# Reordering the start, the first round and the seams of a one-core pool-RWKV7-AdaLN transformer layer

### Which function is being tuned?

```python
mod = (silu(c) @ w_ada + b_ada)
sh1, sc1, gt1, sh2, sc2, gt2 = split(mod, 6)
h = x * (1 + sc1) + sh1
p = h @ w_in
p_pool, p_rwkv, p_gate = split(p, ...)
y_pool = pool_branch(p_pool, pool_mix, pool_scale, w_pool_up)
y_rwkv = rwkv7_branch(p_rwkv, ...)      # token shift, decay and gate LoRAs, wkv7 recurrence in chunks of 64
g_pool, g_rwkv = split(sigmoid(p_gate), 2)
mixed = (g_pool * y_pool + g_rwkv * y_rwkv) @ w_out
x = layer_norm(ALPHA * x + (1 + gt1) * mixed, ln1_g, ln1_b)
h = x * (1 + sc2) + sh2
f = square(relu(h @ w_ff1)) @ w_ff2
x = layer_norm(ALPHA * x + (1 + gt2) * f, ln2_g, ln2_b)
```

### Which lines change?

- The 15 rows of the parameter table are issued two to a step instead of one, the first two weight chunks are issued between the last `w_ada` blocks, and the columns of the first section (sc1) are summed and the parameters taken by VectorE between the two sections instead of behind both; the second section's columns go to another bank.
- The first two products run side by side, six matmuls for each input tile as it becomes ready, and two of the turns of `x` lie between them.
- Round -1 has a table of pieces of its own (`FIRST_SLOTS`), and in every round the `gate` product stands ahead of `yT`.
- At the end of the rounds two weight chunks and the pool mixing weights are loaded earlier, and a `w_hi` rounding moves behind two scalings.
- In the first layer norm the centring of the next tile moves ahead of the sums; VectorE makes the first `h_lo` tile, and GpSimd makes one `w_lo` after the `h_lo` tiles instead of before.

```diff
--- before.py
+++ after.py
@@ -206,7 +206,7 @@
         QUADS = PAIRS // 2
         SLOTS = 27
         PE_ORDER = ["TB", "TK", "O", "BR0", "BR1", "lora0", "mod", "AT0", "AT1", "TV", "AD0", "AD1", "A2T", "norm0", "A4", "A4T",
-                    "D1", "KR0", "KR1", "A8T", "D2", "W0", "inv0", "bonus", "D", "lora1", "K", "HD0", "HD1", "yT", "norm1", "gate",
+                    "D1", "KR0", "KR1", "A8T", "D2", "W0", "inv0", "bonus", "D", "lora1", "K", "HD0", "HD1", "gate", "yT", "norm1",
                     "inv1", "V1", "K2", "TT", "AP0", "AP1", "MR0", "MR1", "N", "OI", "S1", "S2", "S3", "S4", "S5", "S6"]
         BY_ACT = ["TB", "TK", "LT0", "LT1", "TV", "A2T", "A4T", "D1", "D2", "W0", "D", "K", "HD0", "HD1", "V1", "TT", "AP0", "N", "OI"]
         BY_DVE = ["BR0", "BR1", "AT0", "AT1", "AD0", "AD1", "A2I", "A4", "A4I", "KR0", "KR1", "A8T", "KI", "K2", "AP1", "MR0", "MR1",
@@ -335,10 +335,12 @@
 
         PER_SLOT = [1, 1, 1, 2, 2, 1, 1, 2, 1, 1, 1, 2, 1, 1, 0, 2, 1, 3, 3, 1, 2, 1, 1, 1, 1, 1, 1]
         LAST_SLOTS = [2, 2, 2, 1, 1, 1, 1, 1, 1] + [0] * 18
+        FIRST_SLOTS = [0, 3, 0, 3, 0, 0, 3, 0, 3, 0, 0, 0, 3, 6, 0, 3, 0, 3, 3, 3, 3, 0, 0, 0, 0, 0, 0]
+        assert sum(FIRST_SLOTS) == 36
         assert sum(PER_SLOT) == 36 and len(PER_SLOT) == SLOTS
 
         def pieces_in(it, s):
-            return (LAST_SLOTS if it == QUADS else PER_SLOT)[s]
+            return (LAST_SLOTS if it == QUADS else FIRST_SLOTS if it < 0 else PER_SLOT)[s]
 
         def first_chunk(it):
             return 5 + 6 * (it + 1)
@@ -448,17 +450,14 @@
                     sp.wait_ge(sem("ada_used"), q - NADA + 1)
                 if q == 2:
                     sp.wait_ge(sem("ptab_zero"), 1)
-                if 2 <= q < 2 + len(rows):
-                    tab, at, src = rows[q - 2]
+                for tab, at, src in rows[2 * (q - 2):2 * (q - 1)] if q >= 2 else ():
                     sp.dma_start(ptab[at:at + src.shape[0], tab, 0:src.shape[1]], src).then_inc(sem("params_in"), 16)
                 sp.dma_start(ada[q % NADA][:, :], w_ada[0, kt * P:(kt + 1) * P, sec * D:(sec + 1) * D]).then_inc(sem(f"ada_in{q % NADA}"), 16)
+                if q in (2 * KT - 4, 2 * KT - 3):
+                    load_chunk(sp, q - (2 * KT - 4))
                 if q == KT - 1:
                     for j in range(TB):
                         sp.dma_start(xtok[:, j, :], x[0, j * P:(j + 1) * P, :]).then_inc(sem("x_in"), 16)
-            for tab, at, src in rows[2 * KT - 2:]:
-                sp.dma_start(ptab[at:at + src.shape[0], tab, 0:src.shape[1]], src).then_inc(sem("params_in"), 16)
-            for k in range(RING):
-                load_chunk(sp, k)
             lup_next(sp, 0)
             gup_next(sp, 0)
             for k in range(RING, K_UP):
@@ -468,12 +467,16 @@
                 if k == first_chunk(n - 1) and 1 <= n - 2 < QUADS:
                     gup_next(sp, n - 2)
                 load_chunk(sp, k)
-            sp.wait_ge(sem("y_ready"), QUADS)
+            wait_made(sp, "O", QUADS)
+            load_chunk(sp, K_UP)
+            wait_made(sp, "yT", QUADS)
             for g in range(GP):
                 sp.dma_start(wmix[:, g, :], pool_mix[0, g]).then_inc(sem("wmix_in"), 16)
+            load_chunk(sp, K_UP + 1)
+            sp.wait_ge(sem("y_ready"), QUADS)
             sp.dma_start(acc2[:, :], ln2_g.to_broadcast([P, D])).then_inc(sem("ln2_in"), 16)
             sp.dma_start(ada2[:, :], ln2_b.to_broadcast([P, D])).then_inc(sem("ln2_in"), 16)
-            for k in range(K_UP, K_FF + 2 * KT):
+            for k in range(K_UP + 2, K_FF + 2 * KT):
                 load_chunk(sp, k)
 
             with sp.Fori(1, NQ) as q:
@@ -595,12 +598,13 @@
                     slot(it, s)
             for m in (PAIRS - 2, PAIRS - 1):
                 y_low(m)
-            for k in range(K_UP, K_H2):
+            for k in range(K_UP, K_H2 - 1):
                 split_lo(k)
 
-            for f in range(KT):
+            for f in range(1, KT):
                 pool.wait_ge(sem("h2_hi"), f + 1)
                 link(pool.tensor_tensor(h_lo[:, f, :], (f1, f2)[f % 2][:, :], h_hi[:, f, :].bitcast(F32), ALU.subtract), "h2_lo")
+            split_lo(K_H2 - 1)
             with pool.Fori(0, NQ - 1) as q:
                 again = loop_link(pool, counts, q, {"lo_ready": NFF}, "pool_step")
                 for k in range(K_H2, K_H2 + NFF):
@@ -870,10 +874,10 @@
 
             for m in (PAIRS - 2, PAIRS - 1):
                 y_high(m)
-            split_hi(K_UP)
             gate_tanh(3, 0)
             for g in range(2):
                 pool_scaled(g)
+            split_hi(K_UP)
             gate_tanh(3, 1)
             split_hi(K_UP + 1)
             for g in range(2, GP):
@@ -910,7 +914,7 @@
                 hb = (f1, f2)[f % 2]
                 act.wait_ge(sem("ln1_normed"), f + 1)
                 if f >= 2:
-                    act.wait_ge(sem("h2_lo"), f - 1)
+                    act.wait_ge(sem("h2_lo" if f > 2 else "h2_lo_first"), max(1, f - 2))
                 link(act.activation(hb[:, :], res[:, f, :], ACT.Identity, scale=mod[:, 32 + f:33 + f], bias=mod[:, 24 + f:25 + f]))
                 link(act.activation(h_hi[:, f, :], hb[:, :], ACT.Copy), "h2_hi")
             for f in range(KT):
@@ -966,28 +970,32 @@
             dve.wait_ge(sem("c_tanh"), 1)
             link(dve.tensor_scalar(derived[:, CS:CS + KT], derived[:, CS:CS + KT], 0.5, 0.5, ALU.mult, ALU.add))
             link(dve.tensor_tensor(derived[:, CS:CS + KT], derived[:, CS:CS + KT], derived[:, CCOL:CCOL + KT], ALU.mult))
+            def modulation_in():
+                dve.wait_ge(sem("param_cols"), 1)
+                link(dve.tensor_copy(params[:, 0:P], bank[0][:, 0:P]))
+                link(dve.tensor_copy(params[:, P:2 * P], bank[0][:, P:2 * P]))
+                link(dve.tensor_scalar(derived[:, OMM:OMM + 26], params[:, 48:74], -1.0, 1.0, ALU.mult, ALU.add))
+                link(dve.tensor_scalar(der(OMM + 26), col(P + 44), -1.0, 1.0, ALU.mult, ALU.add))
+                link(dve.tensor_scalar(derived[:, OMKA:OMKA + 8], params[:, 98:106], -0.5, 1.0, ALU.mult, ALU.add))
+                link(dve.tensor_scalar(derived[:, HKA:HKA + 8], params[:, 98:106], 0.5, None, ALU.mult))
+                link(dve.tensor_scalar(derived[:, HW0:HW0 + 8], params[:, 74:82], 0.5, None, ALU.mult))
+                link(dve.tensor_scalar(derived[:, HA0:HA0 + 8], params[:, 82:90], 0.5, None, ALU.mult))
+                dve.wait_ge(sem("mod_done"), 1)
+                link(dve.tensor_tensor(mod[:, 8:16], bank[1][:, 0:8], params[:, 8:16], ALU.add))
+                link(dve.tensor_scalar(mod[:, 8:16], mod[:, 8:16], 1.0, None, ALU.add))
+
             for q in range(2 * KT):
                 kt, half = q % KT, q // KT
+                if q == KT:
+                    modulation_in()
                 dve.wait_ge(sem(f"ada_in{q % NADA}"), 16 * (q // NADA + 1))
                 if kt == 0:
                     link(dve.tensor_scalar(acc[:, half, :], ada[q % NADA][:, :], der(CS), None, ALU.mult), "ada_used")
                 else:
                     link(dve.scalar_tensor_tensor(out=acc[:, half, :], in0=ada[q % NADA][:, :], scalar=der(CS + kt),
                                                   in1=acc[:, half, :], op0=ALU.mult, op1=ALU.add), "ada_used")
-            dve.wait_ge(sem("param_cols"), 1)
-            link(dve.tensor_copy(params[:, 0:P], bank[0][:, 0:P]))
-            link(dve.tensor_copy(params[:, P:2 * P], bank[0][:, P:2 * P]))
-            link(dve.tensor_scalar(derived[:, OMM:OMM + 26], params[:, 48:74], -1.0, 1.0, ALU.mult, ALU.add))
-            link(dve.tensor_scalar(der(OMM + 26), col(P + 44), -1.0, 1.0, ALU.mult, ALU.add))
-            link(dve.tensor_scalar(derived[:, OMKA:OMKA + 8], params[:, 98:106], -0.5, 1.0, ALU.mult, ALU.add))
-            link(dve.tensor_scalar(derived[:, HKA:HKA + 8], params[:, 98:106], 0.5, None, ALU.mult))
-            link(dve.tensor_scalar(derived[:, HW0:HW0 + 8], params[:, 74:82], 0.5, None, ALU.mult))
-            link(dve.tensor_scalar(derived[:, HA0:HA0 + 8], params[:, 82:90], 0.5, None, ALU.mult))
-            dve.wait_ge(sem("mod_done"), 1)
-
-            link(dve.tensor_tensor(mod[:, 8:16], bank[1][:, 0:8], params[:, 8:16], ALU.add))
-            link(dve.tensor_scalar(mod[:, 8:16], mod[:, 8:16], 1.0, None, ALU.add))
-            link(dve.tensor_tensor(mod[:, 0:8], bank[1][:, 8:16], params[:, 0:8], ALU.add))
+            dve.wait_ge(sem("mod_done"), 2)
+            link(dve.tensor_tensor(mod[:, 0:8], bank[7][:, 0:8], params[:, 0:8], ALU.add))
             for f in range(KT):
                 dve.wait_ge(sem("x_turned"), f + 1)
                 if f >= 4:
@@ -1299,10 +1307,15 @@
             link(dve.tensor_scalar(m0[:, :], bank[5], float(D // P), None, ALU.mult), "m0_taken")
             link(dve.tensor_tensor(res[:, 0, :], res[:, 0, :], m0[:, :], ALU.subtract), "ln1_centred")
             link(dve.tensor_copy(sum1, res[:, 0, :]))
```

(56 more changed lines are left out.)

### What does the profiler show before the change?

How to read it: one execution, slowest core, us unless ns; L and a number is a source line. 1 busy time by engine, 2 the same in 40 slices (tenths; PEclk the granted TensorE clock), 3 DMA queues, 4 the chain that set the end, 5 groups by cost and what they waited for, 6 DMA issues and landing times.

```text
span 1108.0 us, 25424 instructions
## 1 busy us (share of the span) xinstructions
PE 1008.7 (91%) x10997; PEld 799.2 (72%) x10997; DVE 522.0 (47%) x620; ACT 408.5 (37%) x496; POOL 407.6 (37%) x236
## 2 busy tenths in 40 slices
PE   1898999879988999899899999889999999999992
PEld 1676777666766677677588888768888888888881
DVE  6636578558846775753332155846112112112217
ACT  0345354336234522433532233475224224214311
POOL 7333412402320141123454453436444444444422
PEclk9798999889999998899999999979999999999996
DMA  9322333312432342333334443304323332333201
GB/s 373 101 77 62 97 101 89 91 57 85 114 87 64 98 116 61 96 85 96 116 97 116 135 125 110 93 20 122 106 85 98 105 95 87 102 95 88 84 1 76
DMA packets 153641, 108.08 MB, mean 98 GB/s; under 512 B 5395, under 2 KB 145601, under 8 KB 153537
## 3 DMA queue, kind: packets, MB, share of 16 engines
q1 hardware_dynamic: 143729, 83.46, 25.7%
q10 hardware_dynamic: 9808, 23.08, 7.1%
HBM read 100.23 MB, written 2.10 MB: 92 GB/s over the span
## 4 chain that ended last, share of the span: by engine, by line
PE 76%; DVE 13%; ACT 3%; DMA 2%; issue 2%; POOL 1%; SPq 1%; ACTq 0%; DVEq 0%; POOLq 0%
PE set L1742 23%; PE bank L1742 20%; PE bank L1445 13%; PE set L1499 3%; PE set L1487 3%; PE set L1511 3%; PE set L1523 2%; PE bank L1426 1%; DVE y L1249 1%; PE bank L1844 1%; DVE Q L1020 1%; DMA ptab<-in_mu_shift_dram 1%; DVE Q L1039 1%; PE set L1564 1%; PE set L1534 1%
## 5 line engine op out<-in xcount | busy, mean ns | idle before, releaser
L552 POOL TENSOR_TENSOR w_lo<-w_raw,w_hi 128x1024 fp32r<-128x1024 f32 (+2 forms) x87 | 201.3, 2313 | 443.7 <-ACT w_hi L633 403.6
L608 POOL TENSOR_TENSOR w_lo<-w_raw,w_hi 128x1024 fp32r<-128x1024 f32 x48 | 115.8, 2412 | 145.6 <-ACT w_hi L924 145.5
L661 ACT ACTIVATE Q<-set 128x1024 f32<-128x1024 f32 x56 | 57.4, 1025 | 155.1 <-PE set L1499 83.6
L1445 PE MATMUL bank<-h_hi,w_hi 128*128 128x512 f32 x256 | 110.7, 432 | 0.9 <-issue 0.6
L1445 PE MATMUL bank<-h_hi,w_lo 128*128 128x512 f32 x256 | 108.0, 422 | 0.7 <-issue 0.7
L1445 PE MATMUL bank<-h_lo,w_hi 128*128 128x512 f32 x256 | 108.0, 422 | 0.0
L633 ACT ACTIVATE w_hi<-w_raw 128x1024 fp32r<-128x1024 f32 (+2 forms) x75 | 75.4, 1006 | 81.4 <-PE set L1742 43.5
L924 ACT ACTIVATE w_hi<-w_raw 128x1024 fp32r<-128x1024 f32 x60 | 63.7, 1061 | 110.7 <-PE bank L1742 53.9
L1340 DVE TENSOR_TENSOR f<-t 128x512 f32<-128x512 f32 x32 | 26.4, 825 | 125.5 <-ACT t L933 125.2
L1742 PE MATMUL set<-y_hi,w_hi 128*128 128x512 f32 x192 | 76.1, 396 | 0.0
L1742 PE MATMUL bank<-h_hi,w_hi 128*128 128x512 f32 x192 | 75.8, 395 | 0.0
(11 more groups left out here) (325 smaller groups left out, 2026.9 us busy)
## 6 DMA issues: line engine op xcount, KB each, us to landing
w_raw<-in_w_ff_dram SPq DMA_DIRECT2D x64, 512.0 KB, 3.9
w_raw<-in_w_in_dram SPq DMA_DIRECT2D x46, 512.0 KB, 3.9
y<-in_w_ada_dram ACTq DMA_DIRECT2D x32, 512.0 KB, 3.8
ada<-in_w_ada_dram SPq DMA_DIRECT2D x16, 512.0 KB, 9.4
w_raw<-in_w_rwkv_up_dram SPq DMA_DIRECT2D x8, 512.0 KB, 3.9
w_raw<-in_w_out_dram SPq DMA_DIRECT2D x8, 512.0 KB, 3.8
xtok<-in_x_dram SPq DMA_DIRECT2D x4, 512.0 KB, 9.7
Q<-Q ACTq DMA_DIRECT2D x16, 128.0 KB
```

The costliest lines, as they stand in the source:

```text
L552: link(pool.tensor_tensor(part_of(k, w_lo), part_of(k, w_raw), part_of(k, w_hi).bitcast(F32), ALU.subtract), "lo_ready")
L608: again(pool.tensor_tensor(part_of(k, w_lo), part_of(k, w_raw), part_of(k, w_hi).bitcast(F32), ALU.subtract), "lo_ready")
L661: link(act.activation(by_half(tile), psum_flat(set_of(name)), ACT.Copy), "act_kept")
L1445: mm = pe.matmul(o, w, hx, start=(m == 0), stop=(m == 3 * KT - 1))
```

### How long did it take before?

| what | value |
|---|---|
| median of 3 runs | 1108.73 us (1107.64 to 1111.6) |
| the profiled execution: its time, its span | 1109.78 us, 1108.0 us |
| TensorE matmul busy | 1008.7 us, 91% of the span |
| VectorE, ScalarE, GpSimd busy | 522.0, 408.5, 407.6 us |
| share of TensorE in the chain of work that ended last | 76% (VectorE 13%) |
| mean granted TensorE clock | 0.957 of full speed |
| one `w_hi` rounding on ScalarE (L633), mean | 1006 ns |
| one `w_lo` on GpSimd (L552), mean | 2313 ns |

### What was predicted before the run?

TensorE was taken to bound the kernel (1008.7 of 1108.0 us are matmuls), so only waits could close. The terms: 1108.7 + 2.5 - 4 - 3.5 - 0.9 = 1102.8, with a little clock 1102.5 us; range 1095 to 1109.

### What happened to the run time?

Run time stayed within half a per cent, up by 0.3%.

The changed kernel takes 1112.86 us (median of 20 runs) beside 1108.74 us before (20 runs): a ratio of 1.003, 95% interval 1.0018 to 1.0043. It is slower by 0.3%. The profiled execution has a span of 1112.4 us beside 1108.0.

A forecast was written before the change was run, and what follows sets the result against it.

The forecast's parts named there:

- Size of the gate product: Tail of the rounds: the gate product, taken as 1.9 us, fills the 2.2 us wait on O.
- The start: From the parameter sums to the third product: VectorE's sums end 3.5 us later, h starts 1 us later; 2.5 us slower in all.
- Side-by-side products: First two products: most of the second (about 50 to 55.5 us) saved, but the third waits 4.3 us for its weights.
- Round -1: Between norm1 and inv1: six pieces instead of one against TensorE's 4.7 us wait; the fourth chunk comes 4 us earlier.
- Tail: End of the rounds: gate product fills the 2.2 us wait on O, earlier loads remove 2.0 us on lnv; 3.5 us gained.
- First layer norm: Wait of 3.9 us on h_lo: a shorter VectorE step saves 0.7 to 1 us; 0.9 in the sum.
- The strongest case for a slower kernel: Start: VectorE 6 us late, 4 us hole halves clock, 10 us lost; later gains 4; 1115 us; chance of slower 0.07.

### Why was the prediction wrong?

The forecast was 1102.5 us with a range of 1095 to 1109; measured were 1112.86 us beside 1108.74. It foretold a gain where there was a loss of 0.3%.

**The main cause is the gate product's new place in rounds 1 and 2, whose cost the forecast put at nothing without a reason.** The change puts the gate product ahead of yT (the turn of the output `O`) and norm1 (the sums for the norms of the second pair of heads), where it stood ahead of inv1 (the spreading of the inverse norms). The forecast looked at this only in the tail, where a wait on `O` of 2.2 us was to be filled. But the same line also runs in rounds 1 and 2, where the next round is prepared at the same time. There the gate product's 4.2 us of matmuls had stood between norm1 and inv1 and hid the way from the norms over ScalarE and VectorE to the inverse. Moved ahead, they hide nothing, and by the new list inv1 shares its bank set with gate, so it also waits for the last multiplication of `y`: twice 4.4 us of standing, each with a stretch at the lower clock level, 1.2 GHz, behind it (granted clock over 6 us 0.54 in round 1 and 0.64 in round 2, where it was 1.00 before).

The two rounds took 10.4 us more: 6.6 us more of standing and 3.8 us more for the same matmuls. With only this order put back, the changed kernel took 1101.28 us, 0.9927 of the kernel before; with only this order made in the kernel before, that one took 1122.32 us, 1.0116 of it. With the order kept but the old bank sets, it took 1109.58 us, and 2.1 us of the 4.4 stayed in round 1: the wait is about half the shared bank and half the missing filler. Of the time of rounds 1 and 2 the bank is about half too (6.0 of 12.4 us). By the medians it is a third (3.3 of 11.6 us), but there the old bank sets cost something as well: a wait of 2.1 us for `y` in round 3 is new with them.

The forecast had the tool for it in hand: for round -1 it argued that TensorE waited 4.7 us since just one piece stood between norm1 and inv1. In rounds 1 and 2 there is also just one piece, and what else stood there is exactly what the change moves.

**Size of the gate product.** It was taken as 1.9 us; it is 4.2 us (four float32 matmuls of 512 columns, 1.05 us from start to start). The forecast named no row for its 1.9 us, and the error was small beside the one above.

**The start: a small loss of 2.5 us foretold, 4.4 us measured.** The direction was right and so was the reason that VectorE's second section starts late (24.08 instead of 20.52 us). But the section was to end 3.5 us later and `h` to start 1 us later; it ended 7.0 us later (38.02 instead of 31.06) and `h` started 4.4 us later. The missed term is that two of its sums took 3.27 and 3.25 us instead of 1.30 beside GpSimd's `w_lo` subtractions, which the earlier weight loads had brought forward. With GpSimd made to wait for the sums, all took 1.3 us, the first `h` tile came 2.8 us sooner, and the kernel took 0.9995 of the kernel before instead of 1.003; with the parameters moved back behind the sums instead, just 0.9 us sooner. The Trainium skill, "SBUF — State Buffer", section "SBUF: two separate sides", states that VectorE and GpSimd share a pair of ports as "an exclusive lock, not a bandwidth split", which a VectorE operation with two SBUF inputs needs as well when the GpSimd operation reads SBUF. The trace agrees: the first slow sum ends at 33.42 us, 1.1 us after the end of GpSimd's first subtraction (32.32), and the second at 36.70, 1.1 us after the end of the other (35.60), both times about one undisturbed sum.

**Side-by-side products.** The first two products by turns were put at a saving of most of the second product (2.8 us, if `h` starts 1 us later and the sum is 2.5 us) less 4.3 us of waiting for the third one's weights. In the trace they save 2.1 us and give 2.1 us back: 17.6 us from the first `h` tile to the third product in both kernels. The give-back was seen, but oversized, since the third chunk is a narrow one (0.42 us on ScalarE and 0.73 us on GpSimd, not 1.0 and 2.3). So was the saving: TensorE was busy for 14.6 of the 15.5 us from the first `h` tile to the end of both products, at a granted clock of 0.82, so little more was to be had there.

**Round -1: 4 us foretold, 4.9 measured.** This step was right: six pieces in place of one between norm1 and inv1. The wait of 4.7 us for the inverse fell to 1.7; the table alone made the kernel before 0.9962 of its time.

**Tail: 3.5 us foretold, 5.7 measured from the last `y` to the first layer norm.** The waits on `O` (2.2 us) and on `lnv` (2.0 us) both went. The wait on `O` lay ahead of the last `y`; filled with matmuls, it shows behind it, where TensorE had 603 matmuls left instead of 621. That is 4.3 of the 5.7 us (139.1 us busy instead of 143.4), and the rest is less standing. The clock has a part in it only ahead of the last `y`: in the 50 us up to there it was 1.00 instead of 0.97, and the low stretch before had followed the wait on `O`. The order alone does not do all that: alone it turned the 2.2 us into 3.3 us of waiting for the mixing weights. It takes the earlier loads: with the order put back but the earlier loads kept, the stretch was 141.4 us beside 145.4 before and 139.7 in the changed kernel, so 4.0 of the 5.7 us stay.

**First layer norm: 0.9 us foretold, nothing gained.** The wait on `h_lo` fell from 3.9 to 3.3 us, nearly as was said, but the stretch ahead of it grew by 1.1 us (44.3 to 45.4 us between the mean and the first `h` tile). The two chains, before and after, show where (start us, us, what):

```profile
713.71 3.83 PE set L1806 x24
```

```profile
717.25 5.28 PE set L1830 x24
```

Up to these sums of the last tile VectorE's chain takes 33.4 us in both kernels. The same 24 matmuls then take 1.45 us more, at a granted clock of 0.50 instead of 0.72. Just ahead TensorE had stood for 1.6 and 0.4 us instead of 0.9 and 1.2. No run isolated which part of the change does this, and that stays open.

With the measured terms in the forecast's sum it is 1108.7 + 4.4 - 4.9 + 10.4 - 5.7, which is 1112.9 us; what is left out (round 0, round 3, the first layer norm and the feed-forward part) comes to 0.2 us in all. The strongest case for a slower kernel was VectorE's section ending 6 us late, a hole of 4 us before the third product and a start that loses 10 us. Its first part came about (7.0 us late), but the hole was 1.5 us and the start lost 4.4 us, and with just the order of rounds 1 and 2 put back the kernel is faster in spite of it (1101.28 us).

### What carries over to other kernels?

When an instruction is moved to fill one wait, find every round in which it runs, and ask what it was filling where it stood: between a producer and its consumer even 4 us of unrelated matmuls are a part of the schedule. If buffers are dealt out by place in a list, moving one entry re-deals all the entries behind it, so check which pairs now share a bank and whether the earlier one is held long. A load brought forward also brings forward the work of the engine that it feeds; look at what that engine shares with the one on the critical path.

### What did the runs show of the hardware?

A VectorE `scalar_tensor_tensor` of 128x1024 float32 takes 1.30 us alone and 3.25 to 3.27 us beside a GpSimd `tensor_tensor` of the same size (two of them take 4.77 us alone); the GpSimd pair itself then took 6.49 us. So the overlap costs both: 3.9 us on VectorE and 1.7 us on GpSimd. The share of GpSimd is not fixed: with the parameters taken behind the sums, again two sums were slow (three took 7.93 us), but the two subtractions took 2.34 and 2.62 us.

A wait of TensorE of 4.4 us inside a dense stretch was followed by a stretch at the lower clock in both rounds (0.54 and 0.64 over 6 us). An estimate from these two numbers is a loss of 2.8 and 2.2 us. Yet round 1 took 6.9 us more and round 2 only 3.5. Part of the difference lies at other waits of the same rounds. Behind a wait of 2.12 us for `mod` the clock was low at the start of round 2 before, and full in the changed kernel, while at the start of round 1 it was 0.72 in both (windows before, then after):

```profile
329.00:335.00 6.00, 5.77 (x112) 4.81 (x116) 1.48 (x3) 1.02 (x1) 0.00 (x0) 0.72 0.24 57
```

```profile
335.00:341.00 6.00, 5.86 (x200) 5.21 (x200) 2.85 (x4) 1.02 (x1) 0.00 (x0) 1.00 0.31 76
```

So what a gap costs in clock differs from one time to the next even where its length is the same, and a round's time is no measure of what one of its gaps costs.
